# DeltaNet on 64x64 blocks in a hybrid encoder layer: new block layout, decay path and weight places

## The diff under test

- The matrices of a tile are stored as two stacked 64x64 blocks, 128 partitions by 64 columns a head, so eight heads fit in one bank. Each product of TensorE becomes one 64x64 product for each block, in the rows and columns of the array that belong to it.
- The decay is taken on VectorE: subtract, then clamp at zero and add a mask of 300 in one instruction, then one exponential a tile on ScalarE. The factor of beta and the key norm is applied on GpSimd.
- The keep factor goes into the transition matrix: `keep * I - M`. The chain of states adds only the chunk's own term.
- The query norm moves into the epsilon of the output norm, and the two terms of the output are summed in PSUM. The states are no longer spread to block-diagonal form.
- Branch 0 is multiplied in the level 5 loop, branch 2 in the chain of states.
- There are four places from the start (the fourth opens after the value transposes) and six late ones.

```diff
-RING, LATE = 3, 5
+RING, LATE = 4, 6
-    slots = [0, 1, 2, 0, 1, 0, 2, 0, 1, 2, 0, 1, 0, 2, 0, 2, 0, 1, 2, 0]
-    order = [RING + i for i in range(LATE)] + slots[-RING:]
+    slots = [0, 1, 2, 0, 1, 0, 2, 1, 3, 0, 1, 2, 3, 1, 0, 3, 1, 0, 3, 2, 1, 4]
+    order = [0, 5, 6, 3, 7, 8, 2, 9, 1, 4]
...
                 if place == 0:
-                    filled(sp, ("R", TT - 1))
+                    filled(sp, ("oT",))
                 elif place == 1:
-                    for p in range(2):
-                        released(sp, ("X5", 0, p))
+                    sp.wait_ge(vb0_ready, 1)
+                    filled(sp, ("MB", CHAIN - 1))
                 elif place == 2:
-                    sp.wait_ge(vb0_ready, 1)
-                    filled(sp, ("B", CHAIN - 1))
+                    filled(sp, ("YT",))
                 elif place == 3:
                     released(sp, ("st", CHAIN - 1))
+                elif place == 4:
+                    filled(sp, ("oc",))
                 else:
-                    filled(sp, ("oc",))
+                    sp.wait_ge(merged_ready, 1)
...
+            def scaled_decays(t):
+                r = rows(t)
+                pool.wait_ge(LS_ready, 1)
+                pool.wait_ge(dec_e, t + 1)
+                told(tt(dec[0:r, t % 2], dec[0:r, t % 2], of_heads(of_tile(LS, t, r))), dec_ready)
...
+            def by_unit(key, t, left, right):
+
+                for p in range(2):
+                    for j in range(4):
+                        for a in range(rows(t) // C):
+                            n = (4 * p + j) * C
+                            m = pe.matmul(half(key, a)[:, n:n + C], left[unit(a), p, j, :], right[unit(a), p, j, :],
+                                          start=True, stop=True)
+                m.then_inc(full(key), 1)
...
+                m.then_inc(full(key), 1)
+                branch(0, n)
+                whole_inverse(n + 1)
...
                 for j in range(4):
-                    m = pe.matmul(bank(key)[:, j * DV:(j + 1) * DV], Mb[:, s, j, :], state[:, j, :], start=True, stop=True)
+                    for p in range(2):
+                        m = pe.matmul(half(key, p)[:, j * DV:(j + 1) * DV], Ms[unit(p), s, j, :], state[unit(p), j, :],
+                                      start=True, stop=True)
                 m.then_inc(full(key), 1)
                 if s < 5:
-                    branch(0, s - 1)
-            branch(2, 0)
+                    branch(2, s - 1)
...
-                    for which in range(2 if t == 0 else 1, 0, -1):
-                        for j in range(4):
-                            src = bank(key, r)[:, j * P:j * P + r]
-                            col = t * H + 2 * j + p
-                            if which == 2:
-                                ins = A(AT[:, p, j, :], src, ACT.Relu, bias=gsb[:, col:col + 1], scale=-1.0)
-                            else:
-                                ins = A(dec[0:r, t % 2, p, j, 0:r], src, ACT.Relu, bias=minus_g[0:r, col:col + 1])
-                        link(ins)
-                        d = AT[:, p, :, :] if which == 2 else dec[0:r, t % 2, p, :, 0:r]
-                        ins = A(d, d, ACT.Exp, scale=-1.0)
+                d = dec[0:r, t % 2].rearrange("x p j n -> x (p j n)")
+                act.wait_ge(dec_in, t + 1)
+                A(d, d, ACT.Exp, scale=-1.0).then_inc(dec_e, 1)
...
+                ins = tt(d, pair(bank(key, r)), of_heads(gcs[0:r, t * H:t * H + H]), ALU.subtract)
...
+                stt(d, d, 0.0, times8(strict[0:r, t, :]), ALU.max, ALU.add).then_inc(dec_in, 1)
...
+                    for j in range(4):
+                        ins = stt(Ms[:, s, j, :], tabs[:, T_EYE:T_EYE + C], egsel[:, s, j:j + 1], bank(key)[:, C * j:C * j + C],
+                                  ALU.mult, ALU.subtract)
...
-                link(tt(kept[:, :, :], state, heads(egsel[:, s, :], DV)))
-                released(dve, ("B", s))
-                link(tt(kept[:, :, :], kept[:, :, :], Bs[:, s], ALU.add))
+                released(dve, ("MB", s))
                 filled(dve, key)
-                tt(states[:, s + 1], bank(key, P, 256).rearrange("p (j n) -> p j n", j=4), kept[:, :, :], ALU.add).then_inc(free(key), 1)
+                tt(states[:, s + 1], bank(key, P, 256).rearrange("p (j n) -> p j n", j=4), Bs[:, s], ALU.add).then_inc(free(key), 1)
```

More of the change, by code:

```diff
@@ L122, in shape_tables @@
     blk = (row // B32) == (col // B32)
+    own_half = lambda m: np.where(i[:, None] < C, m[:, :C], m[:, C:])
     parts += [after[t].T | diag for t in range(TT)]
[L124 to L128, removed]
+    parts += [own_half(after[t].T | diag) for t in range(TT)]
+    parts += [NEVER * ~own_half(after[t]) for t in range(TT)]
+    parts.append(NEVER * ~own_half(after[0].T | diag))
+    parts += [own_half((after[t] | diag) & blk) for t in range(TT)]
+    parts += [own_half((after[t].T | diag) & blk) for t in range(TT)]
+    parts += [own_half(after[t].T & ~blk) for t in range(TT)]
     return np.ascontiguousarray(np.concatenate([np.asarray(p, np.float32) for p in parts], axis=1))
@@ L281, in psum_uses @@
     turn(("oT",), (4, 5))
[L283 to L292, removed]
-    for n, t in enumerate(L5):
[L294 to L306, removed]
+    for n, t in enumerate(L5):
+        turn(("Q5", t), (0, 1, 2))
+        if n > 0:
+            use(("R", L5[n - 1]), 3)
+        turn(("X5", t), (0, 1, 2))
+        if n > 0:
+            for s in chunks_in(L5[n - 1]):
+                turn(("MB", s), (6, 7))
+    turn(("YT",), (0, 1, 2))
     use(("br", 0), 4)
@@ L445, in hybrid_encoder @@
         ang = at("ang", [P, 3, (TT + 1) * ROPE // 2], r2 + 36 * KB)
[L446 to L468, removed]
+        Ms = at("Ms", [P, CHAIN, 4, DK], r2)
+        Bs = at("Bs", [P, CHAIN, 4, DV], r2 + 7 * KB)
+        states = at("states", [P, CHAIN + 1, 4, DV], r2 + 16 * KB)
+        Qm = at("Qm", [P, 2, 4, C], r2 + 24 * KB)
+        Rk = at("Rk", [P, 512], r2 + 26 * KB)
+        Rv = at("Rv", [P, 512], r2 + 28 * KB)
+        vb0 = at("vb0", [P, 512], r2 + 30 * KB)
+        zz = at("zz", [P, 512], r2 + 24 * KB)
+        od = at("od", [P, 512], r2 + 26 * KB)
+        YT = at("YT", [P, 2, 4, C], r2 + 28 * KB)
+        o_dn = at("o_dn", [P, 256], hown_start)
+        o_sq = at("o_sq", [P, 256], hown_start + KB)
+        aT = at("aT", [P, NF, P], kT_start)
+        fin = at("fin", [P, 512], kT_start + 4 * P * NF)
+        y_own = at("y_own", [P, 512], kT_start + 4 * P * NF + 2 * KB)
+        squares2 = at("squares2", [P, 512], kT_start + 4 * P * NF + 4 * KB)
+        assert 4 * P * NF + 6 * KB <= 16 * (CORES + 1) * C + 12 * 4 * C
+        late = [at(f"late{i}", [P, BLK], o) for i, o in enumerate((r2 + 32 * KB, tok_start, r1, r2, r2 + 16 * KB, r1 + 16 * KB))]
         places = ring + late
@@ L881, in _, with unit_products @@
                 turned(("vt", t), vT, cols(t))
-            def two_heads(keys, r, left, a, right, b):
+            def unit_products(name, t, left, right):
+                keys = [(name, *t, p) for p in range(2)]
+                first = P * t[0] if t else 0
+                halves_ = range(rows(t[0] if t else 0) // C)
                 for key in keys:
@@ L887, in two_heads @@
                 for j in range(4):
-                    for p, key in enumerate(keys):
-                        q = slice(DK * p, DK * p + DK)
-                        m = pe.matmul(bank(key, r)[:, j * P:j * P + r], left[q, j, a], right[q, j, b], start=True, stop=True)
-                        if j == 3:
-                            m.then_inc(full(key), 1)
+                    for a in halves_:
+                        for p, key in enumerate(keys):
+                            c = slice(first + C * a, first + C * a + C)
+                            m = pe.matmul(half(key, a)[:, C * j:C * j + C], left[unit(p), j, c], right[unit(p), j, c],
+                                          start=True, stop=True)
+                            if j == 3 and a == halves_[-1]:
+                                m.then_inc(full(key), 1)
             def gate_piece(b, n):
@@ L930, in _ @@
                     gate_piece(0, t - 1)
-                two_heads([("G", t, p) for p in range(2)], rows(t), kT, cols(t), kT, cols(t))
+                unit_products("G", (t,), kT, kT)
             released(pe, ("cq",))
@@ L936, in _ @@
             pe.transpose(bank(("cqT",), P, P), cqn[:, :], ident).then_inc(full(("cqT",)), 1)
-            two_heads([("KQ", p) for p in range(2)], P, kT, slice(0, P), qT, slice(0, P))
+            unit_products("KQ", (), kT, qT)
             need(("uq",))
@@ L1080, in _ @@
                 m.then_inc(full(key), 1)
-            def half_way(n):
-                t, r = L5[n], rows(L5[n])
-                for p in range(2):
-                    key = ("Q5", t, p)
-                    pe.wait_ge(X0_ready, 4 * n + 2 * p + 2)
-                    claim(pe, key)
-                    for j in range(4):
```

(141 more changed lines are left out.)

344 lines of the change are left out of this document (158 added, 186 removed).

## What the kernel has to compute

```python
gc = jnp.cumsum(g, axis=-1)
decay = jnp.exp(jnp.where(incl, gc[..., :, None] - gc[..., None, :], -jnp.inf))
L = jnp.where(strict, jnp.einsum('bhnid,bhnjd->bhnij', kb, k) * decay, 0.0)
A = L + jnp.eye(C)
u, w = tri(vb), tri(kb * jnp.exp(gc)[..., None])      # solves with A
attn = jnp.einsum('bhnid,bhnjd->bhnij', q, k) * decay
def step(state, inp):
    v_new = u_i - w_i @ state
    o = (q_i * jnp.exp(gc_i)) @ state + attn_i @ v_new
    state = state * jnp.exp(g_last) + k_dec.T @ v_new
    return state, o
```

## The kernel as it stood

| what | value |
|---|---|
| time, median of 3 runs | 428.44 us (427.38 to 442.48) |
| profiled execution, its own time | 423.68 us |
| its span, slowest core | 422.0 us |
| TensorE matmul busy | 366.5 us (87%) |
| VectorE, ScalarE, GpSimd busy | 206.1, 98.9, 68.7 us |
| data moved | 85.82 MB, 203 GB/s over the span |
| granted TensorE clock, slowest core | 0.896 |

### Profiler output for the unedited kernel

The page is one execution under the profiler, slowest core; times in us unless marked ns, Lnnn a source line. Parts: engine busy times, 40 slices in busy tenths (PEclk is TensorE's granted clock), DMA queues, the critical chain, the costliest instruction groups (busy, mean ns, idle before and its releaser), DMA issues.

```text
span 422.0 us, 5472 instructions; the slowest of 8 cores (401.6 to 422.0 us)
## 1 busy us (share of the span) xinstructions
PE 366.5 (87%) x2143; PEld 226.4 (54%) x2143; DVE 206.1 (49%) x453; ACT 98.9 (23%) x228; POOL 68.7 (16%) x82
## 2 busy tenths in 40 slices
PE   1999999999888789799999798999867899967682
PEld 1787888955543358334442236998552365523230
DVE  1529999668726779997221124576845200000002
ACT  2310223443657501010422222113001110001011
POOL 0072000030033020002062405970000000000000
PEclk9999999999886868788888788999999999998987
DMA  7995600360248249650947559205998999999971
GB/s 200 311 314 178 200 2 2 102 199 1 76 127 274 35 114 324 231 199 23 354 105 229 199 182 314 104 2 176 301 323 278 332 332 346 340 335 340 343 266 25
DMA packets 14060, 85.82 MB, mean 203 GB/s; under 512 B 6308, under 2 KB 6564, under 8 KB 9028
## 3 DMA queue, kind: packets, MB, share of 16 engines
q1 hardware_dynamic: 7808, 81.34, 57.7%
q10 hardware_dynamic: 5556, 2.96, 2.9%
q0 software_dynamic: 672, 1.18, 1.5%
HBM read 84.03 MB, written 1.44 MB: 203 GB/s over the span
## 4 chain that ended last, share of the span: by engine, by line
PE 58%; DMA 14%; DVE 8%; ACT 5%; issue 2%; POOL 1%; ACTq 1%; SPq 0%; DVEq 0%; POOLq 0%
PE psum L769 10%; DMA late<-w_gu 10%; PE psum L903 7%; PE psum L780 7%; DMA ring<-w_gate 5%; PE psum L960 4%; PE psum L1244 3%; PE psum L1156 3%; PE psum L1028 2%; PE psum L986 2%; PE psum L828 2%; PE psum L1100 2%; PE psum L917 2%; PE psum L1116 2%; PE psum L1089 1%
## 5 line engine op out<-in xcount | busy, mean ns | idle before, releaser
L780 PE MATMUL psum<-hT,ring 128*128 128x272 f32 x256 | 62.3, 407 | 8.9 <-DVE hT L1549 8.5
L780 PEld LDWEIGHTS psum<-hT,ring 128*128 128x128 f32 x256 | 50.5, 198 | 20.1 <-DVE hT L1549 8.4
L1545 DVE SCALAR_TENSOR_TENSOR act_s<-psum,small,silu_g 128x128 f32<-128x128 f32 x11 | 3.9, 351 | 67.3 <-ACT silu_g L1280 67.3
L903 PE MATMUL psum<-ring,hown 128*64 128x512 f32 x96 | 31.2, 790 | 5.8 <-DMA ring<-w_gate 3.1
L769 PE MATMUL psum<-late,h2T 128*64 128x256 f32 x224 | 27.1, 399 | 5.6 <-DMA late<-w_gu 5.3
L769 PEld LDWEIGHTS psum<-late,h2T 128*64 128x64 f32 x224 | 16.4, 143 | 15.7 <-DMA late<-w_gu 6.3
L903 PEld LDWEIGHTS psum<-ring,hown 128*64 128x64 f32 x96 | 7.7, 171 | 24.3 <-issue 18.9
L769 PE MATMUL psum<-ring,h2T 128*64 128x256 f32 x128 | 16.2, 411 | 4.3 <-DMA ring<-w_gu 4.3
L1280 ACT ACTIVATE silu_g<-psum,small 128x128 f32<-128x128 f32 x11 | 4.0, 367 | 64.9 <-PE psum L769 64.9
L951 PE MATMUL psum<-memT,ring 128*128 128x256 f32 x64 | 17.1, 438 | 0.0
L960 PE MATMUL psum<-ring,memT 128*128 128x512 f32 x32 | 17.1, 703 | 0.0
(11 more groups left out here) (288 smaller groups left out, 608.4 us busy)
## 6 DMA issues: line engine op xcount, KB each, us to landing
late<-w_gu SPq DMA_DIRECT2D x7, 2048.0 KB, 24.0
ring<-w_gate SPq DMA_DIRECT2D x6, 2048.0 KB, 11.0
ring<-w_gu SPq DMA_DIRECT2D x4, 2048.0 KB, 26.9
ring<-w_br SPq DMA_DIRECT2D x3, 2048.0 KB, 12.0
late<-w_down SPq DMA_DIRECT2D x3, 2048.0 KB, 28.1
late<-w_wo SPq DMA_DIRECT2D x2, 2048.0 KB, 12.2
ring<-w_down SPq DMA_DIRECT2D x2, 2048.0 KB, 26.0
hT<-xT SPq DMA_DIRECT2D x4, 544.0 KB, 10.9
```

The source lines that it names most:

```text
L780: m = pe.matmul(bank(("kv", ct, b), P, TOK // 2), wk[:, k, ct % 4 * P:ct % 4 * P + P], hT[:, k, b * TOK // 2:(b + 1) * TOK // 2], start=k ...
L903: m = pe.matmul(half(("gate", b), u), own(k), w("gate", b, i)[:, k - 4 * i, u * 512:u * 512 + 512], start=k == 0, stop=k == KD - 1)
```

## Expected

Bounds: TensorE's order of work, waiting for the decay pipeline, up to the FFN; the weight stream in it. The span falls about 28 us, 3 us taken back: 428.4 less 25 is 403 us, range 391 to 416 us.

## On the chip

Change in run time: -5.2%.

| | before | after |
|---|---|---|
| time, median of 6 runs each | 427.42 us | 404.74 us |
| ratio, 95% interval | | 0.9476 [0.9423, 0.9528] |
| span of the profiled execution, slowest core | 422.0 us | 402.9 us |
| mean granted clock, that core | 0.896 | 0.875 |

The kernel is 5.2% faster; forecast were 403 us and a range of 391 to 416 us. Ratios compare the executions in which no die of the chip ran at a lower clock than the other, so they can differ from the ratio of the medians.

The account below looks back on a forecast made before the run.

Parts of the forecast that it names:

- FFN start: Start of the FFN after all earlier stages: 19 us earlier, near 317 instead of 336 us.
- Decays: Decay stage: small ScalarE activations go, about 2.2 us of VectorE a tile remains; 9 us gained.
- Fourth place: Weight places in the first part: a fourth one takes away the 3.11 us wait for the gate's weights.
- Inverse loop: Behind attention: GpSimd builds half as much, 3 us gained; branch 0 moves into the loop, 4 us lost.
- Chain and output: State chain drops keep steps, 2 us gained; block-diagonal states and the separate sum before the output go, 6 us gained.
- FFN: FFN weight stream: last gate/up block at 376 us, 17 to 18 us behind it; TensorE alone ends near 391 us.
- The way to the other side: Strongest counter-case: small products at 0.07 us, places free late, lower clock in dense FFN; near 431 us; slower: chance 0.02.

## Looking back

### Why the prediction was right, and where its steps were off

The main cause of the measured 22.7 us (427.42 to 404.74 us) is that TensorE reaches the FFN 18.9 us earlier, on average over the cores (336.0 to 317.2 us), mostly because DeltaNet's matrices take half of the elements in every stage: 7.8 us in the decays, 5.7 us in the inverse loop, 6.5 us in the chain of states and the output. In the inverse loop that rests on the order of the 64x64 products: with the same products ordered so that neighbours share a quarter of the array, the loop took 35.5 us instead of 30.1 us on the one core that kept its full clock, and the kernel, with the other cores at half of the clock in that loop, 425.2 us. The earlier weight stream keeps the gain rather than making it: held back as before, it cost 3 to 5 us (409.7 us). The two parts overlap: the kernel before with half of the FFN's weight bytes left out is 3.3% faster, some 14 us, so both TensorE's arrival and the stream bound it.

That the layout gives the gain in the decays and in the chain is read from the stages; no run put the old layout back alone.

- **FFN start.** Forecast: 19 us earlier, near 317 instead of 336 us. Measured: 18.9 us and 317.2 us. That the sum came out so closely is luck. Its terms missed by up to 7 us and cancelled, and the clocks of the stages differ from execution to execution: three more traces with nearly the same products reached the FFN at 314.9 us (stream held back), 322.2 us (clamp back on ScalarE) and 322.4 us (three places).
- **Decays, 9 us forecast.** 7.8 us measured, at clock 0.82 against 0.74; runs with the same code at 0.71 to 0.72 took 31.6 to 32.5 us, which leaves about 5 us against 37.2 us. The reason given, ScalarE's small activations, is worth at most some 3 us of these: with the clamp back on ScalarE the stage took 35.0 us, and the kernel 404.05 us. The stage now ends in another wait: ScalarE issues ten stores for 6.29 us ahead of the queries' latents, and TensorE waits 7.7 us for these.

```profile
150.47 6.29 ACTq L1412 DMA_DIRECT2D lb<-LX  x10
...
157.47 2.83 PE L796 MATMUL psum<-ring,cqT 128*64 128x384 f32 x8 [7.70 <-ACT cqT L1306]
```

- **Latents, nothing forecast.** On cores at clock 1.00 this stretch took 30.1 us after and 28.5 us before, so the change costs 1.6 us there.
- **Fourth place, 3 us forecast.** With three places the kernel took 407.3 us, 2.6 us more, and TensorE waited 4.6 us for one gate block. Of that, 3.7 us are given back by the shorter wait for the queries' latents behind it (4.0 instead of 7.7 us on that core). So the term counted a wait that another one mostly takes over, and the intervals do not resolve what is left.
- **Inverse loop, 3 us gained and 4 us lost to branch 0.** This is the step that missed. It took 0.05 us an instruction for a 64x64 product in alternating quarters, from a group of 16 in 0.77 us, and concluded that they "barely pay". That row was taken at a granted clock of 0.81 (the window of that group, with the clock third from the end):

```profile
146.03:146.80 0.77, 0.76 (x16) 0.61 (x16) 0.77 (x4) 0.00 (x0) 0.00 (x0) 0.81 0.35 55
```

At full clock that is 0.039 us an instruction (an estimate: 0.77 us times 0.81, over 16). Measured are 1.15 us for 32, or 0.036 us, where the same work took 1.95 us as 16 full instructions. TensorE's work in the loop fell from 33.5 to 23.3 us; 5.7 us of that arrived; stops without a releaser, which only the loop after has (3.5 to 6.8 us a core, see below), are of the size of the rest.
- **Chain and output, 8 us forecast.** 6.5 us measured, at clock 0.82 against 0.94.
- **FFN.** The forecast had the last gate/up block at 376 us and 17 to 18 us behind it, and TensorE alone done near 391 us. The distance was misread: in the trace of before the block lands at 402.6 us of 422.0 us, 19.4 us from the end. The stream was as early as forecast: the block landed at 373.9 us on average and at 379.6 us on the slowest core, and TensorE never waits for a weight of the FFN. What set the end was TensorE. It was granted clock 0.81 there, so a block of products takes 4.36 us instead of 3.60 us, the last gate/up product starts 8.5 us after its block landed (382.4 us), and the stretch between the first and the last gate/up product shrank by 2.5 us only (67.8 to 65.3 us). I had allowed 3 us for contention and clock in all. The forecast had the stream as the limit; in this trace it was the clock. At clock 1.00 the same products take 55.3 us when no weight is late (the kernel with half of the FFN's bytes), so up to 10 us lie in the clock. They can't be had in full: with three places the clock was 0.99 and the stretch took 60.0 us, as the stream then bound its end. Nor is the 0.81 shown to belong to the change, since that kernel ran as dense an FFN with 341 GB/s of weights at 1.00.
- **The way to the other side.** It had the 64x64 products at 0.07 us each, late places and a lower clock, with 431 us. The lower clock came in the trace of the change, the other two did not. The 0.07 us were read from a group of 16 in 1.14 us that lies in one quarter; with all products of the inverse loop in one quarter 32 took 1.90 us, or 0.06 us each, and the kernel 425 us.

The Trainium skill (TensorE: Matmul & The Clock Gate, Part 3: Packing small matmuls) says that a weight load runs ahead beside a running matmul only if it goes to another group of rows. By that rule products in alternating halves of the rows overlap and those in one quarter do not; the traces agree, with 1.15 against 1.90 us for 32 instructions.

### What to carry to other kernels

Before storing block-diagonal matrices as blocks, find a row in the trace where small products alternate between parts of the array, read the clock that this row was granted, and price them by it and not by a row where they share a part; then order the loops so that neighbours alternate. When a change makes TensorE busier in a stretch with full weight traffic on all cores, work the time out at both clocks that dense stretches show (0.81 and 1.00 here), and take the later of TensorE and the stream at each. And compare stages between two traces only where their clocks agree in a stage that the change does not touch; if they don't, take a second trace.

### What was not expected of the hardware

**Instructions ran dry beside the weight stream.** The timeline of TensorE in the inverse loop after, where the idle time before a row has no releaser:

```profile
260.50 0.68 PE L1157 MATMUL psum<-kdec,LX 64*64 64x64 f32 x14 [1.65 <-issue]
...
267.48 0.34 PE L1130 MATMUL psum<-Z,LX 64*64 64x64 f32 x5 [2.53 <-issue]
...
273.35 0.39 PE L1173 MATMUL psum<-v_tok,Rv 64*64 64x64 f32 x10 [1.69 <-issue]
```

Each falls within a group of products that waits for nothing; they add up to 5.9 us. Every core has two or three such stops, 3.5 to 6.8 us in all. With the stream held back, three cores (4, 6 and 7) have none and the other five have one of 1.9 to 2.2 us each. The window of core 4 in that run:

```profile
253.00:277.00 24.00, 22.85 (x646) 19.01 (x648) 16.47 (x42) 4.06 (x9) 10.72 (x9) 1.00 0.38 132
```

The same products fill 22.85 of 24 us, where after they fill 23.33 of 30 us. The page of the kernel after lists a queue of the kind "instruction" beside the weights' queue:

```profile
q8 instruction: 21, 0.34, 0.4%
```

The trace has the time of each of its 21 transfers. On core 4 three of them end at 259.2, 266.2 and 272.0 us, and the products start again at 260.5, 267.5 and 273.4 us, 1.3 to 1.4 us later each time. In the four traces with such stops in the loop, 62 of 64 stops of over 0.8 us end 1.2 to 1.6 us after the end of a transfer of that queue, and the other two 0.7 and 1.0 us after it. With the products in one quarter, which take 1.90 us for 32 instead of 1.15 us, no core has a stop, though core 0 there had full clock and 213 GB/s. So TensorE ran out of instructions where it used them up fast and the weights were flowing. That the weights hold the transfers back is inferred from the run with the stream held back; no run moved it alone. The Trainium skill (Runtime: NRT & Kernel Launch, Instruction fetch mechanics) says that instructions are fetched by DMA in blocks of 16 KiB, 256 instructions, and that the cost of a block's boundary is mostly hidden. The size agrees with the trace: TensorE has 5178 records, matmuls and weight loads together, which is 20.2 times 256. In the loop 256 records are 128 of the products and their loads, about 4.3 us; the transfers start 4.4 to 7.0 us apart in the loop after and 3.9 to 4.3 us apart with the stream held back. Beside the weights the cost is not hidden; the measurement decides.

**A busy TensorE was held at a lower clock.** In the run with neighbours in one quarter, seven of eight cores were granted 0.50 for most of the inverse loop, on core 4 at 58 of 59 us busy; the eighth kept 1.00 with the same program. What separates them the traces don't show.

**The dense FFN had two clocks.** In the trace of the kernel after it was granted 0.81 on all cores for most of the time. With three places, with the products in one quarter and with half of the FFN's bytes left out all cores had 0.95 to 1.00 in it, and with the clamp back on ScalarE two cores had 0.81 and six 0.95 to 0.97. The Trainium skill (TensorE: Matmul & The Clock Gate, Part 1: The HAM clock gate) has a peak-current limit that holds a die at 13/16 of its clock. By that rule the dense stretches would be granted 0.8125. The trace agrees with 0.81 in 321 to 388 us after, but not in the other runs: with three places TensorE was as busy, with the same products and 341 GB/s of weights, and kept 1.00; and with the clamp back cores 4 and 5 had 0.81 from 323 to 368 us, while 6 and 7 of the same die had 1.00. The measurement decides; what chooses the level the traces don't show.
